# Attention with two heads at a time, V in two column tiles, and the sums of p added on GpSimd and DVE

**Trace summary.** One profiled execution on the slowest core, in us unless ns is written; L12 is line 12 of the kernel. 1 busy time (PEld: TensorE's weight loads), 2 busy tenths in 40 slices (PEclk: granted clock), 3 DMA queues, 4 the chain that ended last, 5 costly groups with the idle time before them and its releaser, 6 DMA issues. The chain is left out here.

```text
span 2261.6 us, 32274 instructions
## 1 busy us (share of the span) xinstructions
PE 2046.3 (90%) x13312; PEld 1604.3 (71%) x13312; DVE 1304.2 (58%) x1717; ACT 1010.3 (45%) x1246; POOL 220.2 (10%) x258
## 2 busy tenths in 40 slices
PE   4997896999999999949999749999999999999997
PEld 4996784555577877848888637777777777777586
DVE  3300664444338659653365667676776767676265
ACT  3310212555534344244433235565555656556464
POOL 0112110000000000001000010112111111110000
PEclk9999897999999999979999769999999999999999
DMA  3221320111141231264332178878888888887221
GB/s 134 91 87 63 105 98 23 35 24 21 22 131 59 95 121 50 85 208 150 112 112 91 41 290 287 294 269 297 307 306 286 289 275 295 311 278 265 59 93 66
DMA packets 195280, 352.14 MB, mean 156 GB/s; under 512 B 21408, under 2 KB 70688, under 8 KB 193728
## 3 DMA queue, kind: packets, MB, share of 16 engines
q1 hardware_dynamic: 175216, 286.24, 36.7%
q0 software_dynamic: 19920, 63.84, 8.7%
HBM read 295.57 MB, written 54.44 MB: 155 GB/s over the span
## 5 line engine op out<-in xcount | busy, mean ns | idle before, releaser
L2242 DVE TENSOR_TENSOR e_lo<-e_raw,e_hi 128x2048 fp32r<-128x2048 f32 x196 | 448.6, 2291 | 229.3 <-ACT e_hi L2165 229.3
L2165 ACT ACTIVATE e_hi<-e_raw 128x2048 fp32r<-128x2048 f32 x196 | 375.3, 1916 | 254.4 <-PE ps L161 244.6
L159 PE MATMUL ps<-e_hi,e_xh 128*128 128x512 f32 x512 | 206.3, 403 | 7.5 <-issue 7.5
L161 PE MATMUL ps<-e_hi,e_xl 128*128 128x512 f32 x512 | 203.5, 397 | 0.0
L160 PE MATMUL ps<-e_lo,e_xh 128*128 128x512 f32 x512 | 202.2, 395 | 0.0
L894 DVE TENSOR_REDUCE a_nmax<-ps 128x1 f32<-128x1024 f32 (+1 forms) x80 | 85.1, 1064 | 118.2 <-PE ps L838 118.2
L159 PE MATMUL ps<-act_hi,w_hi 128*128 128x512 f32 (+1 forms) x384 | 143.9, 375 | 6.1 <-DVE w_lo L309 4.3
L869 PE MATMUL ps<-a_p,v_ones 128*128 128x512 f32 (+1 forms) x288 | 140.5, 570 | 0.0
L160 PE MATMUL ps<-act_lo,w_hi 128*128 128x512 f32 (+1 forms) x384 | 138.0, 359 | 0.0
L161 PE MATMUL ps<-act_hi,w_lo 128*128 128x512 f32 (+1 forms) x384 | 137.8, 359 | 0.0
L942 ACT ACTIVATE a_p<-ps 128x512 f32<-128x512 f32 x144 | 82.5, 573 | 103.7 <-PE ps L859 103.2
(11 more groups left out here) (311 smaller groups left out, 4395.4 us busy)
## 6 DMA issues: line engine op xcount, KB each, us to landing
e_raw<-in_w_gate_e SPq DMA_DIRECT2D x32, 2048.0 KB, 12.1
e_raw<-in_w_up_e SPq DMA_DIRECT2D x32, 2048.0 KB, 12.6
e_raw<-in_w_down_e SPq DMA_DIRECT2D x32, 2048.0 KB, 17.9
w_raw<-in_w_blk SPq DMA_DIRECT2D x10, 1024.0 KB, 4.9
w_raw<-fm_scratch SPq DMA_DIRECT2D x80, 128.0 KB, 2.3
w_raw<-in_w_blk SPq DMA_DIRECT2D x16, 512.0 KB, 4.6
fm_scratch<-gate_out POOLq DMA_DIRECT2D x32, 256.0 KB, 2.3
tm_scratch<-m_x POOLq DMA_DIRECT2D x50, 128.0 KB, 2.0
```

The lines of the kernel that those rows point to most:

```text
L159: pe.matmul(out, lh, rh, start=start, stop=False)
L161: return pe.matmul(out, ll, rh, start=False, stop=stop)
L2165: act.activation(hi[:, ks, :], raw[b][:, ks, :], ACT.Copy).then_inc(S["hi"], 1)
L2242: dve.tensor_tensor(lo[:, ks, :], raw[b][:, ks, :], hi[:, ks, :].bitcast(F32), ALU.subtract).then_inc(S["lo"], 1)
```

**Old kernel.**

| | before |
|---|---|
| time, median of 3 runs | 2263.72 us (2261.39 to 2266.86) |
| profiled execution: time, span | 2263.44 us, 2261.6 us |
| TensorE matmul busy | 2046.3 us, 90% |
| DVE busy | 1304.2 us, 58% |
| ScalarE busy | 1010.3 us, 45% |
| GpSimd busy | 220.2 us, 10% |
| first and last exponential of the attention start | 385.4 and 625.2 us |

**Task.**

```python
s = jnp.einsum("bqkgd,bskd->bkgqs", qblk, k).astype(jnp.float32) * scale
p = jax.nn.softmax(s, axis=-1).astype(v.dtype)
return jnp.einsum("bkgqs,bskd->bqkgd", p, v)
```

**Patch.** Two heads (h = 0, 1) of the same KV head run as a pair, with 18 steps for four pairs. Each value matmul has 64 columns of V and writes the 64 rows of its head in a shared bank. The columns of ones are no longer part of it: GpSimd adds up the p tiles of the first head and DVE those of the second, and one matmul with ones for each head and unit (`total`) gives the sums. The scores of a step take two banks of four, p has four buffers for each head instead of three. The maxima of both heads of a tile are made one right after the other. The prompt unit comes first. Division, output store and tile preparation follow by pair and unit.

```diff
-        UNITS = [(c, Q, 0, NT_S) for c in range(0, N_SAMPLE, Q)] + [(N_SAMPLE, N_PROMPT, NT_S, NT)]
+        UNITS = [(N_SAMPLE, N_PROMPT, NT_S, NT), (0, Q, 0, NT_S), (Q, Q, 0, NT_S)]
-        BUILD = 4
-        this_head = {1: [4], 2: [5], 3: [6], 4: [7], 7: [8], 8: [9]}
-        next_head = {10: [0], 11: [1], 12: [2], 13: [3]}
-        row_at = {6: 1, 10: 2}
-        NEXT_ROW = 15
+        FIRST_LARGEST = sum(2 * len(row_tiles[u]) for u in range(2))
+        this_pair = {2: [(2, 4)], 3: [(2, 5)], 4: [(2, 6)], 5: [(2, 7)]}
+        next_pair = {10: [(0, 8)], 11: [(0, 9)], 12: [(1, 0)], 13: [(1, 1)], 14: [(1, 2)], 15: [(1, 3)]}
+        THIS_ROW, NEXT_ROWS = 7, {13: 0, 17: 1}
+        BUILDS = {3: 0, 10: 1}
...
+        def m_bank(n):
+            return O_BANK if n < FIRST_LARGEST and n % 2 else M_BANK
...
         @block.gpsimd
+            def add(i, s):
+                u, j = STEPS[s]
...
+                pool.wait_ge(S["exp_done"], 2 * use + 1)
+                if j == a + 1:
+                    first = p[0][:, (use - 1) % NP, 0:w]
+                else:
+                    first = acc[:, b, 0, 0:w]
+                    pool.wait_ge(S["add0_done"], adds_until[use])
+                pool.tensor_tensor(acc[:, b, 0, 0:w], first, p[0][:, use % NP, 0:w], ALU.add).then_inc(S["add0_done"], 1)
...
         @block.tensor
+            def largest(i, u, m):
+                n, rows = largest_at[i, m]
+                a, z = keys_of(m)
+                for h in range(2):
+                    pe.wait_ge(S["q1_done"], 4 * (i * NU + u) + 2 * h + 2)
+                    at = n + h
+                    bank = m_bank(at)
+                    if at < FIRST_LARGEST:
+                        if at >= 2:
+                            pe.wait_ge(S["mx_read"], at - 1)
+                    else:
+                        pe.wait_ge(S["mx_read"], at)
+                    if rows:
+                        pe.wait_ge(S["row_read"], rows)
+                    for k in range(a, z, Q):
+                        w = min(Q, z - k)
+                        last = pe.matmul(wide(bank)[:, k - a:k - a + w], q1[h][:, tokens(m)], k1[:, kv_of(i), k:k + w], start=True, stop=True)
+                    last.then_inc(S["mx_done"], 1)
...
-                last = pe.matmul(ps[:, O_BANK + unit % 2, 0:w], va[:, j, i * HD:(i + 2) * HD], p[:, use % NP, 0:w], start=(j == a), stop=(j == z - 1))
+                for h in range(2):
+                    last = pe.matmul(ps[rows_of(h), O_BANK + unit % 2, 0:w], values(i, j), p[h][:, use % NP, 0:w],
+                                     start=(j == a), stop=(j == z - 1), skip_group_check=True)
+                last.then_inc(S["pv_done"], 1)
+
+            def total(unit):
...
+                pe.wait_ge(S["add0_done"], adds_until[i * NS + last_of[u] + 1])
+                pe.wait_ge(S["add1_done"], adds_until[i * NS + last_of[u] + 1])
+                pe.wait_ge(S["o_read"], unit + 1)
+                for h in range(2):
+                    last = pe.matmul(ps[rows_of(h), O_BANK + unit % 2, 0:w], va[:, 0, HD:2 * HD], acc[:, unit % 2, h, 0:w],
+                                     start=True, stop=True, skip_group_check=True)
+                last.then_inc(S["sum_done"], 1)
...
         @block.vector
+            def add(i, s):
...
+                dve.wait_ge(S["exp_done"], 2 * use + 2)
...
+                dve.tensor_tensor(acc[:, b, 1, 0:w], first, p[1][:, use % NP, 0:w], ALU.add).then_inc(S["add1_done"], 1)
...
-            walk(build, largest, skip, skip, skip, close, to_cols, to_row)
+            walk(build, largest, skip, add, skip, close, skip, to_cols, to_row)
```

More of the change, by code:

```diff
@@ L106, in __init__ @@
         self.xm = dram("xm_scratch", (T, D))
-        self.inv = dram("inv_scratch", (2, 512))
+        self.inv = dram("inv_scratch", (2, 2, 512))
     def bank(self, n, width=512):
@@ L692, in _, with stage_attention @@
             walk(skip, fm, rope)
-def stage_attention(core, ah, al, tiles, qt, k1, k2, va):
+def stage_attention(core, ah, al, tiles, qt, k1, k2, va, spare):
     nc = core.nc
@@ L699, in stage_attention @@
         Q = 512
[L700 to L703, removed]
+        NP = 4
+        q1, q2 = ([sb(f"a_q{n}_{h}", [P, T], F32R) for h in range(2)] for n in (1, 2))
+        p = [spare[:, :, :].rearrange("p k c -> p (k c)").rearrange("p (n c) -> p n c", n=NP), sb("a_p", [P, NP, Q])]
+        OB = 2
         o = sb("a_o", [P, OB, Q])
+        acc = sb("a_acc", [P, 2, 2, Q])
         inv = sb("a_inv", [P, 2, Q])
-        sums, inv_cols = sb("a_sums", [P, 2, Q // P]), sb("a_inv_cols", [P, 2, Q // P])
+        sums, inv_cols = sb("a_sums", [P, 2, 2, Q // P]), sb("a_inv_cols", [P, 2, 2, Q // P])
@@ L707, in stage_attention @@
         nmax = sb("a_nmax", [P, 2, NT])
         SCALE = HD ** -0.5
-        UNITS = [(c, Q, 0, NT_S) for c in range(0, N_SAMPLE, Q)] + [(N_SAMPLE, N_PROMPT, NT_S, NT)]
+        UNITS = [(N_SAMPLE, N_PROMPT, NT_S, NT), (0, Q, 0, NT_S), (Q, Q, 0, NT_S)]
         STEPS = [(u, j) for u, (_, _, a, z) in enumerate(UNITS) for j in range(a, z)]
-        NS, NU = len(STEPS), len(UNITS)
+        NS, NU, NH = len(STEPS), len(UNITS), HEADS // 2
         last_of = [max(s for s in range(NS) if STEPS[s][0] == u) for u in range(NU)]
-        first_of = [min(s for s in range(NS) if STEPS[s][0] == u) for u in range(NU)]
@@ L715, in stage_attention @@
[L715 removed]
         row_tiles = [range(at // P, (at + w) // P) for at, w, _, _ in UNITS]
[L717 to L725 removed]
+        LAG, SUMS, TO_COLS, TO_ROW = 2, 3, 5, 8
@@ new lines, in stage_attention @@
+        FIRST_LARGEST = sum(2 * len(row_tiles[u]) for u in range(2))
[3 more added lines that the diff above has]
+        BUILDS = {3: 0, 10: 1}
+        TILE_UNITS = (4, 6)
+        names = "zero s_done exp_done pv_done add0_done add1_done sum_done sum_read o_read mx_done mx_read row_tr row_read q1_done q2_done inv_done o_done"
@@ L729, in stage_attention, with adds_that_read, walk @@
         ps = core.ps
-        S_BANK, O_BANK, M_BANK = 0, 3, 5
-        ps_m = ps[:, M_BANK:M_BANK + 2, :].rearrange("p a c -> p (a c)")
+        S_BANK, O_BANK, M_BANK = 0, 4, 6
+        wide = lambda bank: ps[:, bank:bank + 2, :].rearrange("p a c -> p (a c)")
         keys_of = lambda t: (0, N_SAMPLE) if t < NT_S else (N_SAMPLE, T)
-        kv_of = lambda n: n // (HEADS // KV_HEADS)
+        kv_of = lambda i: i // (NH // KV_HEADS)
         tokens = lambda t: slice(t * P, (t + 1) * P)
[L735 to L739, removed]
+        rows_of = lambda h: slice(h * HD, (h + 1) * HD)
+        values = lambda i, j: va[:, j, 2 * kv_of(i) * HD:(2 * kv_of(i) + 1) * HD]
+        closed_at = {i * NS + last_of[u] + LAG: i * NU + u for i in range(NH) for u in range(NU)}
         unit_of = lambda unit: (unit // NU, unit % NU)
-        def walk(build, largest, row, score, value, close, to_cols, to_row):
+        adds_until = [0]
+        for use in range(NH * NS):
+            u, j = STEPS[use % NS]
+            adds_until.append(adds_until[-1] + (1 if j > UNITS[u][2] else 0))
+        def adds_that_read(use):
+            u, j = STEPS[use % NS]
+            return adds_until[use + 1 + (j == UNITS[u][2])]
+        def walk(build, largest, row, score, value, close, total, to_cols, to_row):
             build(0, 0)
@@ L746, in walk @@
             for m in row_tiles[0]:
-                largest(0, m)
+                largest(0, 0, m)
             row(0, 0)
[L749 to L753, removed]
+            for at in range(NH * NS + TO_ROW):
+                i, s = divmod(at, NS)
+                if i < NH:
+                    score(i, s)
+                if LAG <= at < NH * NS + LAG:
                     value(*divmod(at - LAG, NS))
@@ L756, in walk, with count_largest, count_row @@
                     close(closed_at[at])
[L757 to L761, removed]
-                    continue
[L763 to L772, removed]
+                if at - SUMS + LAG in closed_at:
+                    total(closed_at[at - SUMS + LAG])
+                if at - TO_COLS + LAG in closed_at:
+                    to_cols(closed_at[at - TO_COLS + LAG])
+                if at - TO_ROW + LAG in closed_at:
+                    to_row(closed_at[at - TO_ROW + LAG])
+                if i >= NH:
+                    continue
+                if s == 0:
+                    build(i, 2)
+                if s in BUILDS and i + 1 < NH:
+                    build(i + 1, BUILDS[s])
+                if i == 0 and s < 2:
+                    for m in row_tiles[1][2 * s:2 * s + 2]:
+                        largest(0, 1, m)
+                    if s == 1:
+                        row(0, 1)
+                for u, m in this_pair.get(s, []):
+                    largest(i, u, m)
+                if s == THIS_ROW:
+                    row(i, 2)
+                for u, m in next_pair.get(s, []) if i + 1 < NH else []:
+                    largest(i + 1, u, m)
+                if s in NEXT_ROWS and i + 1 < NH:
```

(210 more changed lines are left out.)

10 lines of the change are left out of this document (5 added, 5 removed).

**Effect.** The edit cost 1.8% of the run time.

The changed kernel takes 2305.42 us (median of 4 runs, 2302.34 to 2308.62) beside 2265.29 us for the kernel before on the same chip: a ratio of 1.0177, with a 95% interval of 1.0152 to 1.0202. It is about 40 us slower.

The account below looks back on a forecast made before the run. Maximum steps were bound by the TensorE-DVE loop through one PSUM bank pair. About +5 us a pair in three pairs, some 10 gained in the last and a few lost at the start made about +7: 2270 us, range 2248 to 2294.

Parts of the forecast that it names:

- q copies: Copies on DVE for the next pair's q, standing ahead of reductions; forecast to add 3 to 4 us a pair.
- maximum step: Step making both heads' row maxima through one PSUM bank pair; forecast 4.5 to 4.6 us, against 4.22 before for the pair.
- DVE's add: DVE's adding of p tiles for the sums; forecast about 0.68 us, fitting in a plain step with two exponentials.
- wide steps: Maximum steps whose reduction reads 1024 scores of a row; eight a pair were forecast to cost +3 us.
- narrow ones: Maximum steps whose reduction reads 256 scores of a row; two at about 3.3 us in the forecast's terms.
- row turn: Work straight behind a maximum in step 13; forecast to add 2 us a pair.
- Column tiles overlap: In the value matmuls, two heads' values should take about as long as one head's, 1.02 us.
- plain steps: Steps without maxima; forecast to fall from 2.66 to about 1.85 us a pair, six full ones giving back 5 us.
- short ones: Two short plain steps in each pair; forecast to give back about 1.5 us.
- The start costs a few: Start of the attention, ahead of the pairs' regular course; forecast to cost a few us once.
- The last pair: Fourth pair, with no maxima to make for a successor; forecast to gain some 10 us.
- matmul over the sums: Matmuls on TensorE that give the sums; three a pair were forecast to add 3 us.

**Why the prediction had the direction right and the size wrong.**

Forecast: slower by about 7 us, 2270 us, between 2248 and 2294. Measured: 2305.42 us, slower by 40.

**The main cause** is the one that was forecast: the maxima of the two heads of a query tile are made one right after the other through a single pair of PSUM banks, so that TensorE waits in each such step until DVE has reduced the first head's. With that one reduction cut from 1.21 to 0.15 us, the adds, the q copies and the order of everything as they were, the kernel took 2268.94 us instead of 2305.24, with the scores scaled down in both. So 36 of the 40 us came back, and a maximum step fell by the same 1.06 us, from 4.94 to 3.88. With the two heads' maxima put into different steps and all work kept, it took 2284.67 us. With DVE's adds shortened it took 2307.98 us, with the adds moved behind the reductions 2306.39: neither is the cause.

**The step that failed: a maximum step of "4.5 us, about 4.6 where the add or the q copies stand ahead of the reduction", with no term for the clock.** The bare loop was well sized: with nothing ahead of the reduction a step measured 4.66 us. What stands around it was not.
- The clock was put at nothing. The kernel before held 2.4 GHz from 400 to 620 us (granted clock 1.00). The changed one was granted 0.90 and 0.93 over the two stretches of these 220 us: with only two levels, 38 us at 1.2 GHz. Ahead of each dip TensorE had waited, 1.3 to 4.1 us at a stretch, though not every such wait brought one: behind 2.44 us, at 581.49, the clock stayed at 1.00. After 4.12 us without work, scores took 0.63 us instead of 0.39, and the next step 7.46 us, where the same step of the first pair, at 1.00, took 5.10. The Trainium skill, "TensorE: Matmul & The Clock Gate", section "HAM oscillation — how this bites in real kernels", tells of such a pattern with waits for DMA: the wait between two bursts of matmuls drops the clock, and the next burst begins cold. By that, the trace agrees, with waits for DVE in their place.
- DVE's add was priced at 0.68 us from a multiplication that ran beside an idle GpSimd. By itself the add does take 0.69 us; beside GpSimd's add it takes 1.38 and ends 0.55 us after it. That makes the plainest maximum step 4.93 us at full clock, 0.33 over the forecast, some 9 us over the 28 wide steps. The Trainium skill, "SBUF — State Buffer", section "SBUF: two separate sides", gives GpSimd and a DVE operation with two SBUF inputs one port pair under an exclusive lock, so that the one that starts later waits for all of the other. By that, the trace agrees: an add of only 8 columns still took 0.86 us, and ended at 454.66 with GpSimd's at 454.63.
- In two steps the low half of a tile for the next stage (1.23 us on DVE) stands ahead of a reduction too. The forecast had no term for it.

How much the clock cost can be estimated from the changed kernel's own steps. Against the same step at 1.00 in another pair, or in the run with the scores scaled down, the steps in a dip took some 13 us more in all, without the first two steps and without the two that hold a tile's low half. By the other bound, TensorE was granted the lower clock for 56 us of the attention, against 5 in the kernel before; at half the rate that is worth at most some 25. So by this estimate a third to two thirds of the 40 us came by way of the clock, behind waits that the forecast itself had named.

The ten maximum steps of the third pair took 57.9 us, where the terms of the forecast (eight at 4.6, two narrow ones at about 3.3, the copies, the row turn and the sums) make about 52. At 1.00 the same ten steps make 52.6: the longer add is made up for by the cheaper copies and sums, and what is left is the clock and one tile's low half.

**Column tiles overlap: right, but the plain steps save less than forecast.** Both heads' values took 1.01 us with their gaps; one head's were busy for 1.02 in the kernel before. A plain step of a pair came to 2.01 to 2.13 us, not 1.85: 1.13 for the four scores with the gap at their start, and the 1.01. So it saves about 0.6 us instead of 0.8. The eight plain and short steps of the third pair took 17.5 us, two row turns of 0.8 among them, where the forecast's terms make about 13 (six at 1.85, two short ones at 1.1).

**"The start costs a few": undersized.** Two us stood in the sum, and about 6 came: the first two steps hold eight wide maxima and took 16.7 us where those of a later pair take 3.3, less the 7.4 us that the first score was earlier. The other 11 us that the first pair lost are the price of its maximum steps and of its plain ones, as in the pairs behind it.

**The last pair: right in sign, half the size.** It gained 4.4 us, not 10. Its four maximum steps took 22.3 us, where the forecast's price makes 18.4, and its plain steps 2.13 instead of 1.85.

**The q copies and the row turn: about right.** Behind the reductions instead of ahead, the copies gave 6 us back (2299.26 us), about 2 a pair where 3 to 4 had been put. A row turn straight behind a maximum took 1.8 us (a step of 6.76 beside 4.93), where 2 had been put. The matmul over the sums showed as 0.85 us in a plain step (2.99 beside 2.14) and 0.6 in a maximum step (5.52 beside 4.92), where 1 had been put.

What stays open: the split of the 36 us that the short reduction gave back between the waits and the clock is an estimate. About 30 us are the cut (28 wide steps of 1.06 us); the time at the lower clock in the attention fell from 49 to 35 us, worth at most 7. No run held the clock while the waits stayed. And with the maxima in different steps, 10 us were lost again behind the attention, some 8 of them by the clock, for a reason that these runs don't show.

**What to carry to other kernels.**

When two independent streams are fused into one step, look for a buffer that each used once a step and that is now used twice: what was a loop between two engines, hidden behind the other work of the step, becomes a wait inside it. Spread the uses over the steps (here it gave back half of the loss), or give the second its own buffer (not tried here), before counting what the fusion saves. Price an operation from a row where its neighbours ran too, and price idle time on TensorE twice, since the work behind a long wait may run at half the clock.

**What the runs showed of the hardware.**

- DVE's add of two SBUF operands waits for GpSimd's add under way. In the changed kernel all 56 of its adds of 512 columns began while GpSimd's ran; the median took 1.38 us, and each ended 0.55 us after GpSimd's. An add of 8 columns took 0.86 us and ended with GpSimd's. Where GpSimd was idle at its start, as at 463.33 us in the run with the maxima in different steps, an add of 512 took 0.69.
- A reduction out of PSUM does not wait for it: 1.21 us, begun at 534.40 inside a GpSimd add from 534.26 to 535.61, in the same run.
- Less work on an engine that TensorE waits for gave no time back as long as the wait stayed. With DVE's adds shortened, steps at full clock got 0.29 us shorter, while the granted clock between 580 and 610 us was 0.79, against 0.95 with the adds in full.
- Two 64-column tiles in float32 run side by side: records of the two heads start 0.01 us apart.
